# Gate rows of the chunk stage made once and read back, their exponents a chunk earlier, attention steps moved in the solver's tail

## The diff under test

The rows of accumulated gates of all chunks are made by one product before chunk 0, copied to SBUF, stored to a DRAM scratch and read back per chunk, spread over the partitions, by SP (`load_row`). For chunks 1 to 15 the row product, `spread_gates` and DVE's subtraction go; POOL makes `gd` of the next chunk from the loaded row (`gate_difference`), ACT takes its absolute value in level 4 and its exponent in level 5 of the chunk before, and `egr` comes from the loaded row. DVE's addition to the state moves from the end of a chunk behind the first slot and `normalise` of the next; PE waits for it before the gram matrices. POOL takes the output's roots before it scales the state. In the tail, PE makes the values of step 7 ahead of level 6, only a turn remains behind the level's first product, and slot 10 stands before w and u instead of behind them; ACT copies WT before U.

```diff
+                sp.dma_start(row[:, c % 2, :], t["gates"][c].partition_broadcast(P)).then_inc(row_loaded[c % 2], 16)
...
+            sp.dma_start(t["gates"].rearrange("c (h s) -> (c h) s", h=HEADS), gate_rows[:, :]).then_inc(gate_rows_stored, 16)
+            sp.wait_ge(gate_rows_stored, 16)
+            load_row(1)
...
-            def spread_gates(c):
-                pool.wait_ge(rows_done, c)
-                pool.tensor_tensor(heads(gbc[:, :]), all_heads(ones[:, :]), per_head(cc(g, c)), ALU.mult).then_inc(gbc_done, 1)
+            def gate_difference(c):
+
+                pool.wait_ge(row_loaded[c % 2], 16 * ((c + 1) // 2))
+                pool.wait_ge(e_done, c)
+                pool.tensor_tensor(heads(gd[:, :]), heads(row[:, c % 2, :]), per_head(cc(gc, c)), ALU.subtract).then_inc(g_diff_done, 1)
...
                 pool.wait_ge(k_scaled, c + 1)
-                pool.wait_ge(s_upd, c + 1)
+                wait_at_least(pool, s_done, c)
...
                 if not last:
-                    spread_gates(c + 1)
+                    gate_difference(c + 1)
                     roots(c + 1, 0)
                     roots(c + 1, 1)
+                output_roots(c)
                 pool.wait_ge(o_done, c + 1)
                 row_end = heads(egr[:, :])[:, :, P - 1:P].broadcast_to([P, HEADS, P])
                 pool.tensor_tensor(heads(S_[:, :]), heads(S_[:, :]), row_end, ALU.mult).then_inc(s1_done, 1)
-                output_roots(c)
...
+            def gate_abs(c):
+
+                act.wait_ge(g_diff_done, c + 1)
+                act.activation(gd[:, :], gd[:, :], ACT.Abs).then_inc(abs_done, 1)
+
+            def gate_exponents(c):
+
+                act.wait_ge(abs_done, c + 1)
+                if c:
+                    act.wait_ge(i1_done, c)
+                act.activation(E[:, :], gd[:, :], ACT.Exp, scale=-1.0).then_inc(e_done, 1)
...
                 slot(c, par, 0)
-                act.wait_ge(g_diff_done, c + 1)
-                act.activation(gd[:, :], gd[:, :], ACT.Abs).then_inc(abs_done, 1)
-                act.activation(egr[:, :], bank(3), ACT.Exp).then_inc(egr_done, 1)
+                if c:
+                    act.wait_ge(row_loaded[par], 16 * ((c + 1) // 2))
+                    act.wait_ge(s1_done, c)
+                else:
+                    gate_abs(0)
+                act.activation(egr[:, :], row[:, par, :] if c else bank(3), ACT.Exp).then_inc(egr_done, 1)
...
-                act.wait_ge(abs_done, c + 1)
-                act.activation(E[:, :], gd[:, :], ACT.Exp, scale=-1.0).then_inc(e_done, 1)
+                if not c:
+                    gate_exponents(0)
...
                     slot(c, par, level + 3)
+                    if level == 4 and more:
+                        gate_abs(c + 1)
+                    if level == 5 and more:
+                        gate_exponents(c + 1)
+                slot(c, par, 10)
+                act.wait_ge(w_done, c + 1)
+                act.activation(WT[:, :], bank(1), ACT.Copy).then_inc(w_copied, 1)
                 act.wait_ge(u_done, c + 1)
                 act.activation(U[:, :], bank(2), ACT.Copy).then_inc(u_copied, 1)
-                act.wait_ge(w_done, c + 1)
-                act.activation(WT[:, :], bank(1), ACT.Copy).then_inc(w_copied, 1)
-                slot(c, par, 10)
...
-                pe.wait_ge(s_upd, c + 1)
-                pe.wait_ge(gbc_done, c + 1)
-                for h in range(HEADS):
-                    m = pe.matmul(col(bank(3), h), col(gbc[:, :], h), triu, start=True, stop=True)
-                m.then_inc(rows_done, 1)
+                if begun:
+                    pe.wait_ge(gbc_done, 1)
+                    for h in range(HEADS):
+                        m = pe.matmul(col(bank(3), h), col(gbc[:, :], h), triu, start=True, stop=True)
+                    m.then_inc(rows_done, 1)
...
                 pe.wait_ge(knT_copied, c + 1)
-                pe.wait_ge(egr_done, c + 1)
-                pe.wait_ge(g_diff_done, c + 1)
+                if begun:
+                    pe.wait_ge(egr_done, 1)
+                    pe.wait_ge(g_diff_done, 1)
+                pe.wait_ge(s_upd, c + 1)
...
-                    slot(c, par, level + 3)
+                    if level < IN_HALF:
+                        slot(c, par, level + 3)
+                    else:
+                        turn(c, par, level + 2)
...
+                    if level == IN_HALF - 1:
+                        values(c, par, level + 2)
+                slot(c, par, 10)
                 pe.wait_ge(xt_sub, c * LEVELS + LEVELS)
...
                 m.then_inc(u_done, 1)
-                slot(c, par, 10)
...
+            pe.matmul(bank(OUTPUT)[0:NC * HEADS, 0:P], gall, triu, start=True, stop=True).then_inc(gate_rows_made, 1)
...
+            dve.wait_ge(gate_rows_made, 1)
+            dve.tensor_copy(gate_rows[:, :], bank(OUTPUT)[0:NC * HEADS, 0:P]).then_inc(gate_rows_kept, 1)
+            dve.wait_ge(gate_rows_kept, 1)
...
+            def update_state(c):
+
+                dve.wait_ge(s_done, c + 1)
+                dve.wait_ge(s1_done, c + 1)
+                dve.tensor_tensor(S_[:, :], S_[:, :], bank(3), ALU.add).then_inc(s_upd, 1)
...
                 if not first:
                     normalise(c - 1)
-                dve.wait_ge(rows_done, c + 1)
-                dve.tensor_tensor(heads(gd[:, :]), heads(bank(3)), per_head(cc(gc)), ALU.subtract).then_inc(g_diff_done, 1)
+                    update_state(c - 1)
+                if first:
+                    dve.wait_ge(rows_done, 1)
+                    dve.tensor_tensor(heads(gd[:, :]), heads(bank(3)), per_head(cc(gc)), ALU.subtract).then_inc(g_diff_done, 1)
...
-                dve.wait_ge(s_done, c + 1)
-                dve.wait_ge(s1_done, c + 1)
-                dve.tensor_tensor(S_[:, :], S_[:, :], bank(3), ALU.add).then_inc(s_upd, 1)
```

More of the change, by code:

```diff
@@ L597, in delta_and_attention @@
         minus_half = sbuf("pb_minus_half", [P, HEADS], F32)
+        gate_rows = sbuf("pb_gate_rows", [NC * HEADS, P], F32)
+        row = sbuf("pb_row", [P, 2, HEADS * P], F32)
         oss = sbuf("pb_oss", [P, HEADS], F32)
@@ L636, in delta_and_attention @@
         beta_steps = sem("pb_beta_steps")
+        gate_rows_made = sem("pb_gate_rows_made")
+        gate_rows_kept = sem("pb_gate_rows_kept")
+        gate_rows_stored = sem("pb_gate_rows_stored")
+        row_loaded = [sem(f"pb_row_loaded{par}") for par in range(2)]
         block = ctx.enter_context(nc.Block())
@@ L711, in _, with load_row @@
             load_z(0)
+            def load_row(c):
+                if c >= 3:
+                    sp.wait_ge(g_diff_done, c - 1)
+                    sp.wait_ge(egr_done, c - 1)
+                sp.dma_start(row[:, c % 2, :], t["gates"][c].partition_broadcast(P)).then_inc(row_loaded[c % 2], 16)
+            sp.wait_ge(gate_rows_kept, 1)
+            sp.dma_start(t["gates"].rearrange("c (h s) -> (c h) s", h=HEADS), gate_rows[:, :]).then_inc(gate_rows_stored, 16)
+            sp.wait_ge(gate_rows_stored, 16)
+            load_row(1)
             def store(c):
@@ L721, in chunk @@
                     load_raw(c + 1)
+                    if c:
+                        load_row(c + 1)
                 for v in range(UNITS):
@@ L1282, in _ @@
             normalise(NC - 1)
+            update_state(NC - 1)
             finish(NC - 1)
@@ L3315 @@
 SCRATCH = {"dn": (12, P, S), "dn_samp": (12, P, NSAMP), "z": (4, P, TOK), "at4": (12, P, S), "at16": (12, P, S),
-           "ba": (36, TOK), "bias_flat": (len(DILS), FLAT), "U": (len(DILS), S, UROW), "mix": (KD, P, TOK),
+           "ba": (36, TOK), "bias_flat": (len(DILS), FLAT), "U": (len(DILS), S, UROW), "gates": (NC, HEADS * P), "mix": (KD, P, TOK),
            "x1": (P, KD, TOK), "a": (KF, P, TOK), "x2": (NB, P, KD, TB)}
```

## What the kernel has to compute

```python
gc = cumsum(g)                                        # accumulated gates of the chunk, per head
decay = exp(where(incl, gc[:, None] - gc[None, :], -inf))
kb = kc * bc[..., None]
a_mat = where(strict, kb @ kc.T * decay, 0) + eye
u = triangular_solve(a_mat, vc * bc[..., None])
w = triangular_solve(a_mat, kb * exp(gc)[..., None])
intra = where(incl, qc @ kc.T * decay, 0)
q_dec, k_dec = qc * exp(gc)[..., None], kc * exp(gc[-1] - gc)[..., None]
v_new = u - w @ state
o = q_dec @ state + intra @ v_new
state = state * exp(gc[-1]) + k_dec.T @ v_new
```

## Where the time went without the edit

| what | value |
|---|---|
| median of 3 runs | 3510.49 us (3505.62 to 3513.5) |
| profiled execution, its own time | 3513.7 us |
| span of the profile | 3511.9 us |
| PE busy | 3261.3 us, 93% |
| DVE busy | 2205.6 us, 63% |
| ACT busy | 1418.2 us, 40% |
| POOL busy | 1501.4 us, 43% |
| granted TensorE clock, mean | 0.967 of full speed |

### Profiler output for the unedited kernel

The page is one execution under the profiler, slowest core; times in us unless marked ns, Lnnn a source line. Parts: engine busy times, 40 slices in busy tenths (PEclk is TensorE's granted clock), DMA queues, the critical chain, the costliest instruction groups (busy, mean ns, idle before and its releaser), DMA issues. The chain is left out here.

```text
span 3511.9 us, 63270 instructions
## 1 busy us (share of the span) xinstructions
PE 3261.3 (93%) x25058; PEld 3098.7 (88%) x25058; DVE 2205.6 (63%) x2748; ACT 1418.2 (40%) x3076; POOL 1501.4 (43%) x982
## 2 busy tenths in 40 slices
PE   8999999887999999968959999999999899999997
PEld 7999999846778777758959999999999899999997
DVE  6554122265666666658759999999988344434665
ACT  5111122135656565543325445454444343433332
POOL 3111111003322332313217988988877354645232
PEclk9999999968999999989989999999999999999998
DMA  3544244375333333335445554553532545555221
GB/s 121 86 73 72 96 168 167 120 224 160 101 100 90 101 105 100 99 104 154 149 135 165 180 169 139 198 184 121 167 108 88 193 162 197 170 189 185 100 81 67
DMA packets 304804, 473.25 MB, mean 135 GB/s; under 512 B 62830, under 2 KB 250414, under 8 KB 287232
## 3 DMA queue, kind: packets, MB, share of 16 engines
q1 hardware_dynamic: 304584, 470.21, 43.3%
HBM read 342.08 MB, written 161.50 MB: 143 GB/s over the span
## 5 line engine op out<-in xcount | busy, mean ns | idle before, releaser
L78 PE MATMUL gu_ps<-gu_xhi,gu_whi 128*128 128x344 f32 x1848 | 598.2, 324 | 18.4 <-DVE gu_xlo L2595 13.5
L80 PE MATMUL gu_ps<-gu_xlo,gu_whi 128*128 128x344 f32 x1848 | 594.1, 321 | 0.0
L79 PE MATMUL gu_ps<-gu_xhi,gu_wlo 128*128 128x344 f32 x1848 | 590.5, 320 | 0.0
L2436 POOL TENSOR_TENSOR gu_wlo<-gu_wsum,gu_whi 128x512 fp32r<-128x512 f32 x264 | 418.4, 1597 | 93.6 <-ACT gu_whi L2462 93.6
L78 PE MATMUL pa_proj<-pa_h_hi,pa_whi 128*128 128x412 f32 x1160 | 407.5, 351 | 18.9 <-DVE pa_h_lo L414 16.3
L79 PE MATMUL pa_proj<-pa_h_hi,pa_wlo 128*128 128x412 f32 x1160 | 407.4, 351 | 0.0
L80 PE MATMUL pa_proj<-pa_h_lo,pa_whi 128*128 128x412 f32 x1160 | 406.1, 350 | 0.0
L78 PEld LDWEIGHTS gu_ps<-gu_xhi,gu_whi 128*128 128x128 f32 x1848 | 349.3, 189 | 22.9 <-DVE gu_xlo L2595 12.5
L2939 POOL TENSOR_TENSOR pe_wlo<-down_w,pe_whi 128x1408 fp32r<-128x1408 f32 x76 | 256.1, 3380 | 252.8 <-ACT pe_whi L2974 252.5
L79 PEld LDWEIGHTS gu_ps<-gu_xhi,gu_wlo 128*128 128x128 f32 x1848 | 349.9, 189 | 0.4
L80 PEld LDWEIGHTS gu_ps<-gu_xlo,gu_whi 128*128 128x128 f32 x1848 | 349.1, 189 | 0.0
(11 more groups left out here) (392 smaller groups left out, 7515.6 us busy)
## 6 DMA issues: line engine op xcount, KB each, us to landing
gu_w<-in_w_gate_up SPq DMA_DIRECT2D x66, 1024.0 KB, 5.6
down_w<-in_w_down SPq DMA_DIRECT2D x78, 704.0 KB, 4.1
scratch_at<-pa_work SPq DMA_DIRECT2D x24, 1024.0 KB, 5.6
pb_qkv<-scratch_at SPq DMA_DIRECT2D x32, 768.0 KB, 4.8
scratch_a<-gu_row SPq DMA_DIRECT2D x110, 172.0 KB, 5.9
out_new_cache_k<-in_cache_k SPq DMA_DIRECT2D x8, 2046.0 KB, 11.4
out_new_cache_v<-in_cache_v SPq DMA_DIRECT2D x8, 2046.0 KB, 11.5
pa_w<-in_w_in SPq DMA_DIRECT2D x29, 512.0 KB, 6.4
```

Of the source, the lines that this page charges most:

```text
L78: pe.matmul(out, w_hi, a_hi, start=first, stop=False)
L79: pe.matmul(out, w_lo, a_hi, start=False, stop=False)
L80: return pe.matmul(out, w_hi, a_lo, start=False, stop=last)
L2436: pool.tensor_tensor(w_lo[:, i, :], w_piece(W_PIECES[i], par), w_hi[:, i, :].bitcast(F32), ALU.subtract).then_inc(w_lo_done, 1)
```

## A guess before measuring

The prediction took TensorE to bound the chunk stage: 1.1 us at the head plus 0.7 at the tail, 1.8 us times 15 is 27 us, less about 1 us for store and load; 3510.5 - 26 = 3484 us, range 3470 to 3501.

## Timing with the edit

New time over old: 0.9875, so faster.

| | before | after |
|---|---|---|
| median of 3 runs, us | 3510.49 (3505.62 to 3513.5) | 3467.8 (3464.51 to 3468.47) |
| ratio | | 0.9875, 95% interval 0.9855 to 0.9894 |
| profiled execution: own time, span, us | 3513.7, 3511.9 | 3464.51, 3462.8 |
| granted TensorE clock, mean | 0.967 | 0.970 |

42.7 us, or 1.2%, faster; by the interval between 37 and 51 us. The prediction was 3484 us, 3470 to 3501: the right side, but the gain was undersized, and the time lies 2.2 us under the range.

The account below looks back on a forecast made before the run.

Parts of the forecast that it names:

- TensorE sets the pace, so only removed work or filled idling counts, and the row product is worth 1.0 us and its wait 0.55: Chunk stage: TensorE, busy 41.99 of 46.00 us, paces it; removing the row product saves 1.0 us, its state wait 0.55.
- The head keeps 1.1 us of 1.55: Chunk head: 1.1 us kept rather than 1.55, since the next attention step hangs on DVE and ACT.
- At the tail 1.0 us of waits is filled, and ACT's absolute value gives 0.3 us back: Solver tail: waits of 0.53 and 0.51 us filled, some 0.3 us lost to ACT's absolute value, 0.7 us stays.
- The gate rows' store and load cost 1 us at the beginning: Beginning: storing and loading the gate rows costs about 1 us, once.
- The sum, 1.8 us times 15: Chunk stage: 1.8 us saved per chunk over 15 chunks, 27 us in all.
- The way to a slower kernel: DVE's addition before the second score step waits for POOL: Chunk head: this wait and ACT's level passes hold TensorE 3.2 us a chunk, giving 3519 us; slower had chance 0.07.

## Looking back

### Why the prediction was right in direction and too small

The main cause of the measured outcome is two reorderings, each worth about 1 us in each of 15 chunks. The first: attention steps moved ahead of two TensorE waits at the end of the triangular solver. The tail's edits alone on the kernel before cut a chunk from 45.80 to 44.66 us and the kernel by 20.9 us, and undoing them in the new kernel put 1.12 us a chunk back. The second: DVE's addition to the state moved behind the first score step of the next chunk, with POOL taking the output's roots before it scales the state. With both back in their old places a chunk took 44.30 instead of 43.36 us, 13.9 us in 15 chunks. The product that the change removed is not among the causes by its own time: four such products put back where they had stood left the chunk at 43.41 us.

- *TensorE sets the pace, so only removed work or filled idling counts, and the row product is worth 1.0 us and its wait 0.55.* This step failed. TensorE is busy 42 of 46 us, but at the head of a chunk the first turn needs ACT's first exponent, and TensorE can be no earlier than that. The chain to it runs over POOL's roots, DVE's scaled q and first score step, and ACT. Before the change the row product and its wait lay in the shadow of that chain. These are the exponent's end on ACT and the first turn on PE in the trace before:

```profile
1043.13 0.18 ACT L871 ACTIVATION_READ_ACCUMULATOR pb_e<-pb_s,pb_uo 128x1 f32 x1
```

```profile
1042.88 0.45 PE L993 MATMUL pb_ps<-pb_vtok,pb_eT 128*64 128x64 f32 x8
1043.37 0.66 PE L981 MATMUL pb_ps<-pb_const,pb_e 128*128 128x128 f32 x4
```

The exponent ended at 1043.31 us and the first turn began at 1043.37. TensorE's work before it ended at 1043.33, so no wait is listed there, and yet an earlier end of that work would have brought nothing. In the new kernel the same product put back ahead of the first turn cost 0.05 us a chunk, and behind it, where no such wait follows, 0.83 us. With the product and its wait gone and the exponents a chunk ahead, but the state's addition in its old place, the chunk was only 0.36 us shorter than with the tail's edits alone (44.30 against 44.66 us). What the gate rows' detour gave was mainly freedom of order: without a product in bank 3 the state need not be added before the chunk begins. The Trainium skill, "Perfetto Trace Analysis", section "Optimization Strategy", says to look for the gaps on the engine that matters and for what ends each of them. The trace after agrees, since the gap before the first turn (0.79 us) and not the busy share told what a product there costs; in the trace before, that gap was closed to 0.04 us, and the list of gaps did not show the chain behind it.
- *The head keeps 1.1 us of 1.55.* It kept 1.32 us: from the output products to the turned k 6.66 became 4.95 us, and from there to the gram matrices 5.12 became 5.51 us. The reason given beside the product, that the score step no longer stands behind the state's addition, was right; its size was 0.95 us, not 0.7, because the addition's 0.4 us wait for POOL went out of the way with it. The exponents a chunk ahead gave another 0.21 us: with them back in their own chunk the new kernel's chunk took 43.57 instead of 43.36 us. So the 1.1 came near the measured 1.32 partly by luck: it was meant as what is left of removed TensorE work, which by itself was worth next to nothing, while the chain's part was larger than given.
- *At the tail 1.0 us of waits is filled, and ACT's absolute value gives 0.3 us back.* This term was mis-sized: the tail kept 1.12 us, not 0.7. The absolute value did use up ACT's slack, but TensorE lost nothing by it: with absolute value and exponent taken out of the levels the tail was as long as with them, and so was the 0.19 us wait for ACT's copy of Y.
- *The gate rows' store and load cost 1 us at the beginning.* No such loss is seen: from the stage's first product to its first gram matrices it is 19.6 us before and 19.7 us after.
- *The sum, 1.8 us times 15.* It was 2.44 us in an undisturbed chunk (1.12 for the tail, 0.94 for the place of the state's addition with POOL's order, 0.21 for the exponents a chunk ahead, each by undoing it; 0.17 us was not put down to one edit), 37.2 us over 15 chunks by the profile, 38.1 us over the stage. The other 4.6 us of the measured 42.7 lie outside the changed code, within the interval of 37 to 51 us; between kernels with the same code ahead of the stage, that code alone ended up to 11 us apart from profile to profile. With the stage's 38.1 us alone the time would have been 3472.4 us, inside the range, so the mis-sized terms moved the time near its lower edge, and the scatter carried it past.
- *The way to a slower kernel: DVE's addition before the second score step waits for POOL.* It did not: in the trace after, the addition follows the normalisation without idle time: the score step and the normalisation stand ahead of it, and POOL has scaled the state by 1028.02 us, before DVE comes to the addition at 1028.33 us.

### What to carry to other kernels

An engine that is busy 92% of a stretch can still be tied to another engine's chain at one point. Work ahead of that point costs nothing as long as it fits into the wait (here 0.9 us of it cost 0.05 us), and removing it gives nothing until the chain that ends the wait is shortened. Where a buffer shared by two steps fixes their order, the gain of separating them may be the new order, so ask first what the freed order lets run earlier. Waits that come from a round trip to another engine can be filled by independent steps from behind them; here two waits of 1.04 us together gave 1.12 us, their full length, because the steps that were moved were not waiting themselves.

### What the runs showed of the hardware

Two products of eight matmuls took longer behind a wait than the same products without one. These are rows of the source line of w's weight loads, before and after (minimum, median and maximum, ns):

```profile
L1094 PEld LDWEIGHTS pb_ps<-pb_XT,pb_kbg x128: 186/192/338, 846.3 to 1537.1; 128*128 128x128 f32 x128
```

```profile
L1142 PEld LDWEIGHTS pb_ps<-pb_XT,pb_kbg x128: 190/192/192, 842.3 to 1495.8; 128*128 128x128 f32 x128
```

With the wait of 0.51 us in front, a load took up to 338 ns, without it none took over 192 ns, and the steps of w and u in the timelines went from 1.00 and 0.98 us to 0.90 and 0.89 us. So filling the wait gave 0.19 us beyond its recorded length. The row product is the other: 0.99 us to the next product behind its 0.55 us wait (loads up to 333 ns), 0.90 us when it was put back without a wait (none over 192 ns). It does not hold for every product: the first turn took 0.49 us to the next one both behind its 0.79 us wait and without a wait. What makes the difference, and why u, which follows w directly, gained too, was not tried.
